# Last down projection, its result and its rows by output halves, with 14 unread matmuls in TensorE's waits at the end

## The edit

In the last step of the last item, `down` finishes output columns 0 to 511 before it begins 512 to 1023, and ScalarE and VectorE make `y_hi` and `y_lo` in two halves, the first released by a count of its own. The last scatter signals after each half, and ScalarE waits for each half by itself. Nine matmuls of 512 columns into bank 1, which nothing reads, stand between the last down projection and the wait for the last scatter, and five more behind the scatter.

```diff
--- before.py
+++ after.py
@@ -921,6 +921,13 @@
                     act.activation(hdT[:].rearrange("p a n -> p (a n)"), ps[:, p % 2, 0:2 * P], ACT.Copy).then_inc(hd_ready, 1)
 
                 def y_high(p):
+                    if last and p == STEPS - 1:
+                        act.wait_ge(scattered, it * STEPS + p + 1)
+                        act.wait_ge(y_last, 1)
+                        act.activation(y_hi[:, 0:512], ps[:, 2, :], ACT.Copy).then_inc(y_hi_last, 1)
+                        act.wait_ge(m_done, freed(it, "C", 2 * p + 1))
+                        act.activation(y_hi[:, 512:D], ps[:, 3, :], ACT.Copy).then_inc(y_hi_ready, 1)
+                        return
                     act.wait_ge(m_done, freed(it, "C", 2 * p + 1))
                     if p:
                         act.wait_ge(scattered, it * STEPS + p + 1)
@@ -968,8 +975,8 @@
 
             rounds(act, item, again)
 
-            act.wait_ge(y_last, 1)
             for half in range(2):
+                act.wait_ge(y_last, half + 2)
                 act.activation(ys_hi[:, 512 * half:512 * half + 512], ps[:, 4 + half, :], ACT.Copy).then_inc(y_hi_last, 1)
             link(act.activation(stats[:, 0, 7:8], eps_t[:, 0:1], ACT.Sqrt))
 
@@ -1436,6 +1443,12 @@
                                              op0=ALU.mult, op1=ALU.mult).then_inc(hid_ready, 1)
 
                 def y_low(p):
+                    if last and p == STEPS - 1:
+                        dve.wait_ge(y_hi_last, 1)
+                        dve.tensor_tensor(y_lo[:, 0:512], ps[:, 2, :], y_hi[:, 0:512].bitcast(F32), ALU.subtract)
+                        dve.wait_ge(y_hi_ready, it * STEPS + p + 1)
+                        dve.tensor_tensor(y_lo[:, 512:D], ps[:, 3, :], y_hi[:, 512:D].bitcast(F32), ALU.subtract).then_inc(y_ready, 1)
+                        return
                     dve.wait_ge(y_hi_ready, it * STEPS + p + 1)
                     dve.tensor_tensor(y_lo[:], ps[:, 2:4, :].rearrange("p a n -> p (a n)"), y_hi[:].bitcast(F32),
                                       ALU.subtract).then_inc(y_ready, 1)
@@ -1491,7 +1504,7 @@
             dve.tensor_copy(stats[:, 1, 7:8], eps_t[:]).then_inc(y_fin, 1)
             for half in range(2):
                 cols = slice(512 * half, 512 * half + 512)
-                dve.wait_ge(y_hi_last, half + 1)
+                dve.wait_ge(y_hi_last, half + 2)
                 dve.tensor_tensor(ys_lo[:, cols], ps[:, 4 + half, :], ys_hi[:, cols].bitcast(F32), ALU.subtract)\
                     .then_inc(y_lo_last, 1)
             for k in range(KT):
@@ -1854,10 +1867,10 @@
                 ins = pe.transpose(ps[:, 2, 36 * t:36 * t + 36], lgT[:, P * t:P * t + P], ident[0:36, 0:36])
             ins.then_inc(logits, 1)
 
-            def dense(n):
+            def dense(n, bank=0):
 
                 for i in range(n):
-                    pe.matmul(ps[:, 0, :], ht_hi[:, 0, 0:P], ht_hi[:, 0, 0:512], start=True, stop=True)
+                    pe.matmul(ps[:, bank, :], ht_hi[:, 0, 0:P], ht_hi[:, 0, 0:512], start=True, stop=True)
 
             def shift_rows(half):
                 for q in range(4):
@@ -2001,13 +2014,16 @@
                     s = ITEM.index(("C", 2 * p))
                     wait_slots(pe, it, s)
                     pe.wait_ge(hd_ready, it * STEPS + p + 1)
-                    for a in range(2):
-                        for half in range(2):
-                            w = slice(D * a + 512 * half, D * a + 512 * half + 512)
-                            for e2 in range(2):
-                                rows = slice(CAP * e2, CAP * e2 + CAP)
-                                ins = pe.matmul(ps[rows, 2 + half, :], hdT[:, a, rows], moe_slot((s + e2) % RING_M)[:, w],
+                    split = last and p == STEPS - 1
+                    for x in range(4):
+                        a, half = (x % 2, x // 2) if split else (x // 2, x % 2)
+                        w = slice(D * a + 512 * half, D * a + 512 * half + 512)
+                        for e2 in range(2):
+                            rows = slice(CAP * e2, CAP * e2 + CAP)
+                            ins = pe.matmul(ps[rows, 2 + half, :], hdT[:, a, rows], moe_slot((s + e2) % RING_M)[:, w],
                                                 start=a == 0, stop=a == 1)
+                        if split and x == 1:
+                            ins.then_inc(y_last, 1)
                     ins.then_inc(m_done, 2)
 
                 def scatter_step(p):
@@ -2092,8 +2108,13 @@
 
             rounds(pe, item, again)
 
+            dense(9, 1)
             pe.wait_ge(y_fin, 1)
-            scatter(STEPS - 1, stop=True).then_inc(y_last, 1)
+            for half in range(2):
+                d = slice(512 * half, 512 * half + 512)
+                pe.matmul(ps[:, 4 + half, :], sel_eT[:, STEPS - 1, :], y_hi[:, d], start=False, stop=False)
+                pe.matmul(ps[:, 4 + half, :], sel_eT[:, STEPS - 1, :], y_lo[:, d], start=False, stop=True).then_inc(y_last, 1)
+            dense(5, 1)
             out_banks = (0, 2, 4)
             for k in range(KT + 1):
                 if k < KT:
```

## The computation

```python
hid = jax.nn.silu(jnp.einsum('nd,edf->nef', hf, w1)) * jnp.einsum('nd,edf->nef', hf, w3)
hid = hid * comb[:, :, None].astype(hid.dtype)
out = jnp.einsum('nef,efd->nd', hid, w2)
...
    x = x + mod[:, 5] * hier_moe(h2, w_group, b_group, w_router, b_router, w1, w3, w2)
...
y_prompt = rms_norm(xp, final_g)
y_sample = rms_norm(xs, final_g)
```

## Where the time went without the edit

| | |
|---|---|
| median of 3 runs | 680.72 us (675.51 to 685.03) |
| profiled execution, its own time | 674.63 us |
| its span in the profile | 672.9 us |
| mean granted TensorE clock | 0.978 |
| busy: TensorE matmul, weight load, VectorE, ScalarE | 613.6, 431.3, 321.1, 214.0 us |
| last down projection (L2009), from and for | 645.34, 3.61 us on the chain |
| granted clock 644 to 648, 648 to 652 | 1.00, 1.00 |
| granted clock 652 to 656, 656 to 660, 660 to 664 | 0.68, 0.50, 0.96 |
| matmul busy in these five stretches of 4 us | 3.79, 1.56, 2.39, 4.00, 3.66 us |
| last out_t (L1505) on the chain | from 668.39, 1.28 us |

### Its profile

The page is one execution under the profiler, slowest core; times in us unless marked ns, Lnnn a source line. Parts: engine busy times, 40 slices in busy tenths (PEclk is TensorE's granted clock), DMA queues, the critical chain, the costliest instruction groups (busy, mean ns, idle before and its releaser), DMA issues.

```text
span 672.9 us, 9371 instructions
## 1 busy us (share of the span) xinstructions
PE 613.6 (91%) x3549; PEld 431.3 (64%) x3549; DVE 321.1 (48%) x683; ACT 214.0 (32%) x417; POOL 22.1 (3%) x35
## 2 busy tenths in 40 slices
PE   2879999979799999999999999999999999997764
PEld 1668878877799999899988753444444444432223
DVE  1643266975667576355553644333433333341125
ACT  4523333213455454433431430222122121311122
POOL 1000006000000000000011100000000000000000
PEclk9989999989899999999999999999999999999997
DMA  8998779977104802831037949999999999999912
GB/s 300 340 311 257 251 260 302 291 225 209 58 1 129 194 1 71 242 126 63 0 126 246 324 138 353 385 348 367 367 385 349 367 367 381 352 368 367 377 59 94
DMA packets 152542, 164.09 MB, mean 244 GB/s; under 512 B 10404, under 2 KB 140856, under 8 KB 152504
## 3 DMA queue, kind: packets, MB, share of 16 engines
q1 hardware_dynamic: 147560, 161.18, 73.2%
q10 hardware_dynamic: 4944, 2.39, 1.3%
HBM read 161.46 MB, written 2.10 MB: 243 GB/s over the span
## 4 chain that ended last, share of the span: by engine, by line
PE 78%; DMA 7%; DVE 5%; SPq 4%; ACT 3%; issue 2%; ACTq 1%; DVEq 0%
PE ps L1986 15%; PE ps L1515 13%; PE ps L1517 12%; PE ps L1516 12%; PE ps L2009 7%; DMA raw<-w_in 3%; DMA raw_m<-w 3%; SPq L566 2%; PE ps L1552 2%; SPq L574 2%; PE ps L1967 1%; DMA raw<-w 1%; PE ps L1957 1%; PE ps L1958 1%; PE ps L1968 1%
## 5 line engine op out<-in xcount | busy, mean ns | idle before, releaser
L1515 PE MATMUL ps<-h_hi,w_hi 128*128 128x384 f32 x288 | 101.0, 351 | 5.1 <-ACT sq L820 4.7
L1517 PE MATMUL ps<-h_hi,w_lo 128*128 128x384 f32 x288 | 97.6, 339 | 0.0
L1516 PE MATMUL ps<-h_lo,w_hi 128*128 128x384 f32 x288 | 97.4, 338 | 0.0
L523 DVE TENSOR_TENSOR w_lo<-raw,w_hi 128x1024 fp32r<-128x1024 f32 (+1 forms) x66 | 71.2, 1091 | 30.1 <-ACT w_hi L513 29.4
L1986 PE MATMUL ps<-raw,xp 128*64 128x512 f32 x320 | 73.3, 598 | 4.1 <-DMA raw<-w 3.7
L513 ACT ACTIVATE w_hi<-raw 128x1024 fp32r<-128x1024 f32 (+1 forms) x66 | 61.6, 947 | 20.3 <-DMA raw<-w_in 17.7
L1515 PEld LDWEIGHTS ps<-h_hi,w_hi 128*128 128x128 f32 x288 | 54.8, 190 | 11.5 <-issue 9.5
L1516 PEld LDWEIGHTS ps<-h_lo,w_hi 128*128 128x128 f32 x288 | 54.8, 190 | 0.6 <-issue 0.5
L1517 PEld LDWEIGHTS ps<-h_hi,w_lo 128*128 128x128 f32 x288 | 54.6, 189 | 0.0
L1986 PEld LDWEIGHTS ps<-raw,xp 128*64 128x64 f32 x320 | 21.9, 136 | 43.2 <-issue 42.5
L2009 PE MATMUL ps<-raw_o,hdT 128*64 128x512 f32 x96 | 43.7, 597 | 0.0
(11 more groups left out here) (338 smaller groups left out, 1089.9 us busy)
## 6 DMA issues: line engine op xcount, KB each, us to landing
raw<-w SPq DMA_DIRECT2D x80, 512.0 KB, 8.9
raw<-w_mod SPq DMA_DIRECT2D x24, 1024.0 KB, 9.1
raw_m<-w SPq DMA_DIRECT2D x32, 512.0 KB, 8.6
raw<-w_in SPq DMA_DIRECT2D x28, 512.0 KB, 6.5
raw_o<-w SPq DMA_DIRECT2D x12, 1024.0 KB, 11.0
raw_g<-w SPq DMA_DIRECT2D x8, 1024.0 KB, 9.7
raw<-w SPq DMA_DIRECT2D x8, 1024.0 KB, 10.0
raw<-w_in SPq DMA_DIRECT2D x7, 1024.0 KB, 9.0
```

The lines of the kernel that those rows point to most:

```text
L523: eng.tensor_tensor(cut_chunk(w_lo, kind, i % SPLIT), raw_chunk(kind, s % RING, part), cut_chunk(w_hi, kind, i % SPLIT).bitcast(F32), ALU. ...
L1515: pe.matmul(out, a_hi, b_hi, start=start, stop=False)
L1516: pe.matmul(out, a_hi, b_lo, start=False, stop=False)
L1517: return pe.matmul(out, a_lo, b_hi, start=False, stop=stop)
```

## Measured

Change in run time: -0.45%.

The changed kernel took 674.57 us (median of 20 runs, 670.84 to 679.09); the kernel before took 678.13 us over 20 runs (675.15 to 685.03). The ratio is 0.9955 with a 95% interval of 0.9934 to 0.9976, so the change saves 0.45% (0.24% to 0.66%), about 3.1 us. The three runs of before that were known first had a median of 680.72 us, 2.6 us above that of the twenty. Two of the 35 runs of before that stand beside the first experiments were over 1.5% slower than the fastest and are left out of the ratios and of the table of clocks.

The account below looks back on a forecast made before the run. Bound by a chain of single waits, partly by TensorE's clock. Saving 0.8 us (first put-back) plus about 1.9 (clock) makes 2.7 (7 in 10); 680.7 less 2.7, and one more, gives 677.0 us, range 672.5 to 681.5.

Parts of the forecast that it names:

- a shorter chain behind the last down projection: From the last down projection to the first put-back: halves and earlier signal bring that put-back about 0.8 us nearer.
- TensorE's clock staying at 2.4 GHz through the put-backs: Put-backs: unread matmuls fill idle 2.44 and 1.41 us; if the clock holds, about 1.9 us saved.
- The flag for the last scatter: Behind the last down projection, ending at 649.0: with halves, y_lo and the flag could stand at about 650.5.
- The signal after the first half of the scatter: Last scatter: signalling after its first half gives about 0.5 us more.
- The nine unread matmuls: Ahead of the last scatter: 0.24 us each from 649.0, holding it until about 651.15; only 0.3 us of the halves' gain kept.
- The five behind the scatter: Five unread matmuls behind the last scatter: end at about 653.3, as ys_lo becomes ready.
- The first put-back: Behind the last scatter: starts near 653.3 instead of 654.04, about 0.8 us earlier.
- Five put-back steps: Put-backs from 654.04 to 660.28: about 4.4 us instead of 6.24 if the clock holds, 0.85 each, the first longer.
- the two terms: End of the kernel: 0.8 us from the earlier first put-back and about 1.9 us from the clock, sum about 2.7 us.
- The centre of 677.0 us: Whole kernel: 680.7 less 2.7, and one more because the profiled execution and lowest run of before lie at 675.
- the clock's fall only in the put-backs or in the nine unread matmuls: Put-backs: 0.8 us saved if it still falls there; in the nine: 0.48 us each, about 2 us lost, 682.7 us.
- the base: Time of the kernel before from which the forecast started: 680.7 us.

Follow-up runs that it names:

- the first experiments: Changed kernel without its 14 unread matmuls, 0.9974; kernel before with only those 14, 0.9974; changed kernel with the nine only, 0.9960, or the five only, 0.9990.
- the changed kernel with eight more: Changed kernel plus eight unread matmuls into bank 0, in the wait ahead of the last but one scatter, directly before the last down projection: 675.23 us, ratio 0.9981.

## Afterwards

### Why the prediction was right

The prediction said a little faster, by about 2.7 us: 0.8 us from a shorter chain behind the last down projection, with part of the halves' gain eaten by the nine unread matmuls, and 1.9 us from TensorE's clock staying at 2.4 GHz through the put-backs. The kernel went from 678.13 to 674.57 us, ratio 0.9955 (0.9934 to 0.9976), about 3.1 us.

**Main cause.** In the traces the larger part of the gain is that TensorE no longer runs the put-backs at 1.2 GHz. Before, TensorE idled 2.44 us ahead of the last scatter and 1.41 us behind it, and the granted clock was 0.50 from about 653.5 to 660.3, 6.8 us; a second trace of the same kernel shows it again, 6.8 us long. With the 14 unread matmuls and nothing else changed, the clock was 1.00 and the time from the first put-back to the last output row fell from 14.35 to 12.29 us, 2.06 us; the changed kernel has 12.26 us. With the 14 taken out of the changed kernel the fall was back in the put-backs, 3.4 us long. The mean granted clock over the runs rose from 0.974 to 0.979, which is 7.1 +- 1.3 us less at half clock; with the unread matmuls alone it was 4.4 +- 1.7 us less. The Trainium skill says on the page TensorE: Matmul & The Clock Gate, Part 1, that the default state is throttled and activity releases it; the traces agree in that the clock fell in the put-backs in all three traces of kernels without the added matmuls (two of before, one of the halves alone), and in none of the five with all or some of them.

**The chain, point by point.**

- The flag for the last scatter, set by VectorE behind y_lo, was predicted about 1.5 us after the down projection. With the halves alone it came 1.42 us after (649.11 to 650.53), against 2.38 us before (649.01 to 651.39). This was right.
- The signal after the first half of the scatter was to give about 0.5 us. With the halves alone the first put-back came 2.14 us after the scatter began, against 2.61 us before: 0.47 us, right.
- The nine unread matmuls were said to hold the scatter until 2.15 us after the down projection. They took 2.26 us, and the flag stood at about 653.1 while they ran until 653.95: right in kind, 0.1 us too short.
- The five behind the scatter were to end just as ys_lo becomes ready, and to hold nothing. With the five and without the nine the first put-back came 0.20 us later than with no unread matmul; with both groups it came no later than with the nine alone.
- The first put-back was predicted 0.8 us nearer. It came 4.14 us after the down projection (651.69 to 655.83) against 5.03 us: 0.89 us. Without any unread matmul it came after 3.61 us. So the halves are worth 1.42 us, and the unread matmuls take 0.53 us of that by standing in the way.
- Five put-back steps were to take about 4.4 us instead of 6.24; they took 4.16 us (655.83 to 659.99). A step at the full clock was put at 0.85 us, and two take 1.73 us. They come in pairs: on the chain two of VectorE's additions (0.75 us) and TensorE's three transposes and one put-back step (0.92 us) take turns.

Together the end part, from the end of the last down projection to the start of the last out_t, is 2.98 us shorter (19.38 to 16.40), where 2.7 us were forecast: the two terms were each 0.1 to 0.2 us small.

**What the prediction missed without harm.** The centre of 677.0 us lay 2.4 us above the measured 674.57, because it started from a median of three runs, 680.72 us, and corrected that by only 1 us; twenty runs of before have 678.13. The step that failed is the base, not the difference. And it looked for the clock's fall only in the put-backs or in the nine unread matmuls. In the profiled execution of the changed kernel it fell in the last down projection, from about 646.7 to 650.1, and made it 5.28 us instead of 3.61 us. None of the 14 had run by then, so they neither caused nor could prevent it. Because of this 1.67 us, and as it had come to the down projection 1.0 us later, the two profiled spans, 672.9 and 672.6 us, differ by 0.3 us while the medians differ by 3.6 us.

**What stays open.** The timed runs do not rank the parts: the halves alone gave 0.9974 (0.9951 to 0.9997), the unread matmuls alone 0.9974 (0.9941 to 1.0008), the changed kernel 0.9955 (0.9934 to 0.9976). By medians the halves alone took 2.3 us off and the unread matmuls alone 1.2 us, the other way round from the traces, with intervals too wide to tell. The split of 2.1 us for the clock and 0.9 us for the chain rests on single traces. How often the clock falls in the put-backs of either kernel was seen in few traces. In all five traces with unread matmuls it had also fallen once or twice between 628 and 654, ahead of them, and in the three without it had not (1.00 from 600 to the end of the down projection). In the two with the last fall farthest ahead (the unread matmuls alone, and the changed kernel with eight more) it had been back at 1.00 for over 20 us when the scatter began, so there the put-backs at 1.00 do not follow right on a fall; but that a fall ahead makes the next one less likely is not excluded by the traces. Only the mean clock of the runs, which counts every fall, speaks against it. Whether the nine or the five suffice is not settled: with either group alone the put-backs had clock 1.00, but in both traces the clock had fallen in the down projection just before. With the halves alone the fall lasted 3.4 us and not 6.8 us, for which the runs give no reason.

### What to carry to other kernels

In a tail where TensorE waits for other engines in turn, look at the granted clock of the stretch behind the wait before counting its matmuls: 1.2 GHz there cost 2.1 us in this tail, nearly as much as the wait of 2.4 us itself, and matmuls that nothing reads, put into the wait, may buy it back. Count them against the wait that is left after the other parts of the change, not the old one: nine fitted the wait of 2.4 us with nothing by halves, and held the scatter once the halves had cut it to 1.4 us. For a gain of half a per cent compare the stretch that was changed, and the clock over many runs; one profiled span, or three runs of before, can be off by as much as the whole effect.

### What the runs showed of the hardware

- The clock can fall inside a busy stretch. In the changed kernel's profile it fell about 0.4 us into a dense down projection (at 646.7), behind 2.0 us of idle time and a scatter of 1.2 us, while the same wait and scatter ahead of the same down projection brought no fall there in either trace of before. The same program does not have its falls at the same place in each execution.
- Over 35 runs of one kernel, time at half clock averaged 35 us of about 675, with the mean clock between 0.965 and 0.979: it goes with the spread from run to run (correlation of clock and time -0.81 in these runs, -0.72 without the two longest, -0.38 in the 17 others of the same kernel).
- A fall in the stretch that waits for weights need not cost its full price. With the unread matmuls alone one fell into the last up projections, and sixteen of their matmuls took 5.16 us instead of 3.65 us; the next sixteen followed without a wait for their weights, where before they waited for a transfer. From the start of the one group to the start of the other it was 6.4 us instead of 6.0, so that 0.4 of the 1.5 us were left.
